# Holding sample-state and weight loads until the last convolution result has landed, in a fused hybrid GLA/convolution layer

## The edit

On TensorE and ScalarE the sixth gate group, `gb(6)`, goes ahead of the sums over the channels. ScalarE gets a one-column `Ln` behind it, into a spare column, ahead of its wait for the sums. GpSimd's queue loads its slabs `GB1`, `ZB0`, `ZB1` in steps 1, 3, 5 instead of 0, 2, 4. `WB0` (step 6 before) and the first eight sample states are issued once the last `cv` move of the half has landed, four states ahead of `WB0` and four behind it. The first four states are used after `zb` group 5 instead of 3.

```diff
@@ TensorE
             gb(4)
             gb(5)
+            gb(6)
 
             for b, (c0, n) in enumerate(STB[hf]):
                 p = ps.take(pe, "stat", hf, b)
...
                 ps.give(("stat", hf, b), v_var, hf, b)
-            gb(6)
             if hf == 0:
...
                     fm("zb", g_zb, (hf, c), f"ZB{c // 4}", c % 4 * 128, hT, b, a_zb, hf, c, b)
-                if hf == 0 and c in (3, 7):
-                    for q in range(c - 3, c + 1):
+                if hf == 0 and c in (5, 7):
+                    for q in range(4) if c == 5 else range(4, 8):
                         sample_q(q)
@@ ScalarE
-            for c in (2, 3, 4, 5):
+            for c in (2, 3, 4, 5, 6):
                 for b in range(nb):
                     gb(c, b)
+            A(out=small[:, 108:109], in_=epsb, func=AF.Ln)
             for b, (c0, n) in enumerate(STB[hf]):
                 act.wait_ge(*g_stat.ge(hf, b))
                 for i in range(2):
                     ins = A(out=meanb[64 * i:64 * i + 64, c0:c0 + n], in_=ps.of("stat", hf, b)[0:64, 0:n], func=AF.Copy, scale=1.0 / D)
                 ins.then_inc(*a_mean.up(hf, b))
-            for b in range(nb):
-                gb(6, b)
@@ GpSimd
-                if j % 2 == 0:
-                    load_slab(at(("GB1", "ZB0", "ZB1", "WB0")[j // 2]))
+                if j in (1, 3, 5):
+                    load_slab(at(("GB1", "ZB0", "ZB1")[j // 2]))
 
             def load_s0b(q):
-                pool.wait_ge(*(g_so.ge(q - 8) if q >= 8 else g_conv.ge(0, 7, 1)))
-                if q == 0:
+                if q >= 8:
+                    pool.wait_ge(*g_so.ge(q - 8))
+                elif q == 0:
                     pool.wait_ge(*o_hs.ge(7))
-                if q == 7:
                     pool.wait_ge(*e_cv[2].ge(0, 6))
                 pool.dma_start(out=S0b[q % 8][:], in_=sgla[q]).then_inc(*e_s0b[q % 8].up(q))
-            if hf == 0:
-                for q in range(8):
+            pool.wait_ge(*e_cv[3].ge(hf, 7))
+            if hf == 0:
+                for q in range(4):
+                    load_s0b(q)
+            load_slab(at("WB0"))
+            if hf == 0:
+                for q in range(4, 8):
                     load_s0b(q)
             load_slab(at("WB1"))
             if hf == 0:
```

## The program it belongs to

```python
def hybrid_layer(x, p, s0, conv_buf, ...):
    h = rmsnorm(x, g_pre)
    q, k, v, z_a, r, glu_in, z_b, g_a, g_b = jnp.split(h @ w_in, SPLIT_POINTS, axis=-1)
    ...
    o, s_new = gla_chunked(q, k, v, log_a, s0)          # s0: the states of the samples
    y_a = (rmsnorm(o, g_gla) * jax.nn.silu(z_a)) @ w_a_out
    glu_a, glu_g = jnp.split(glu_in, 2, axis=-1)
    u = glu_a * jax.nn.sigmoid(glu_g)
    cv, new_buf = causal_dwconv(u, conv_buf, w_dw, b_dw)   # width 31, per channel
    cv = jax.nn.silu(layernorm(cv, g_ln, b_ln))            # mean and variance over channels
    y_b = (cv * jax.nn.silu(z_b)) @ w_b_out
    merged = jax.nn.sigmoid(g_a) * y_a + jax.nn.sigmoid(g_b) * y_b
    x = x + merged @ w_o
    x = x + jax.nn.sigmoid(x @ w_pg) * (p @ w_pe)
    return x, s_new, new_buf
```

## Where the time went without the edit

| What | Value |
|---|---|
| time, median of 3 runs | 912.02 us (907.83 to 915.31) |
| the profiled execution's own time | 914.17 us |
| its span (slowest core, core 7) | 913.1 us |
| spans of the 8 cores | 885.6 to 913.1 us |
| granted TensorE clock, core 7 | 0.972 |
| TensorE matmuls busy | 847.5 us (93%) |
| VectorE / ScalarE / GpSimd busy | 510.0 / 403.6 / 151.1 us |
| DMA, mean rate | 126 GB/s |
| slab, median from issue to landing | 12.8 us |
| `S0b` state, the same | 8.6 us |
| piece of `rep`, first half, the same | 2.8 us |
| piece of `cv`, first half, the same | 7.1 us |

### Profiler output for the unedited kernel

How to read it: one execution, slowest core, us unless ns; L and a number is a source line. 1 busy time by engine, 2 the same in 40 slices (tenths; PEclk the granted TensorE clock), 3 DMA queues, 4 the chain that set the end, 5 groups by cost and what they waited for, 6 DMA issues and landing times.

```text
span 913.1 us, 17044 instructions; the slowest of 8 cores (885.6 to 913.1 us)
## 1 busy us (share of the span) xinstructions
PE 847.5 (93%) x5832; PEld 488.1 (53%) x5832; DVE 510.0 (56%) x839; ACT 403.6 (44%) x818; POOL 151.1 (17%) x238
## 2 busy tenths in 40 slices
PE   4799999977977999999999999999997989999995
PEld 1346667756754666665544444455664434444542
DVE  3759305655632942746578683267583484245568
ACT  2466444634645712452346743356573750210244
POOL 2300101212120010220057001012112000000045
PEclk9999999989998999999999999999998999999998
DMA  8946754767491289895453869766476239983004
GB/s 220 176 77 93 104 89 61 107 94 99 67 165 25 47 155 192 169 242 107 119 125 146 143 172 191 198 154 101 92 123 140 67 109 202 215 167 94 1 24 161
DMA packets 66487, 114.91 MB, mean 126 GB/s; under 512 B 42386, under 2 KB 46610, under 8 KB 60259
## 3 DMA queue, kind: packets, MB, share of 16 engines
q0 software_dynamic: 13776, 59.02, 41.1%
q1 hardware_dynamic: 52628, 54.81, 20.6%
HBM read 145.96 MB, written 19.65 MB: 181 GB/s over the span
## 4 chain that ended last, share of the span: by engine, by line
PE 70%; DMA 11%; SPq 10%; DVE 4%; issue 3%; ACT 1%; POOL 0%; DVEq 0%; ACTq 0%; POOLq 0%
PE ps L322 35%; PE ps L345 18%; PE ps L333 6%; SPq L1490 5%; SPq L1500 5%; DMA rep<-ur 5%; PE ps L425 3%; DMA gss<-Sout 3%; DMA cv<-co 2%; PE pst L372 2%; DMA slab<-wslab 2%; PE ps L723 2%; PE ps L625 1%; DVE Sout L1054 1%; ACT co L850 1%
## 5 line engine op out<-in xcount | busy, mean ns | idle before, releaser
L322 PE MATMUL ps<-hA,slab 128*128 128x384 bf16 (+1 forms) x1344 | 212.1, 317 | 2.7 <-ACT zr L925 2.0
L322 PE MATMUL ps<-hB,slab 128*128 128x512 bf16 x896 | 201.1, 382 | 5.0 <-DVE Sout L1054 5.0
L322 PEld LDWEIGHTS ps<-hA,slab 128*128 128x128 bf16 x1344 | 130.0, 98 | 77.8 <-issue 5.1
L322 PEld LDWEIGHTS ps<-hB,slab 128*128 128x128 bf16 x896 | 87.7, 99 | 107.6 <-issue 10.1
L1322 POOL DMA_DIRECT2D slab<-wslab x48 | 27.9, 583 | 362.0 <-PE ps L322 235.3
L425 PE MATMUL ps<-rep,wc 128*128 128x128 bf16 x640 | 53.7, 234 | 19.4 <-DMA rep<-ur 18.3
L1152 DVE TENSOR_TENSOR ur<-sg,ps 128x384 bf16<-128x384 bf16 (+2 forms) x40 | 23.2, 581 | 85.0 <-PE ps L322 85.0
L1326 POOL TENSOR_SCALAR small<-small 128x1 f32<-128x1 f32 (+3 forms) x51 | 28.9, 566 | 224.1 <-ACT on L883 168.0
L425 PEld LDWEIGHTS ps<-rep,wc 128*128 128x128 bf16 x640 | 51.7, 108 | 21.0 <-issue 20.8
L345 PE MATMUL ps<-slab,x1T 128*128 128x512 bf16 x256 | 58.5, 379 | 0.0
L322 PE MATMUL ps<-za,slab 128*128 128x384 bf16 (+2 forms) x320 | 58.3, 342 | 0.0
(11 more groups left out here) (185 smaller groups left out, 1302.5 us busy)
## 6 DMA issues: line engine op xcount, KB each, us to landing
slab<-wslab POOLq DMA_DIRECT2D x48, 1024.0 KB, 12.8
xt<-x_p SPq DMA_DIRECT2D x16, 512.0 KB, 12.2
S0f<-sgla SPq DMA_DIRECT2D x16, 512.0 KB, 7.2
gss<-Sout SPq DMA_DIRECT2D x16, 512.0 KB, 6.1
y_p<-xt SPq DMA_DIRECT2D x15, 512.0 KB, 2.7
xa<-x_p SPq DMA_DIRECT2D x8, 512.0 KB, 15.3
S0b<-sgla POOLq DMA_DIRECT2D x16, 256.0 KB, 8.6
xb<-x_p SPq DMA_DIRECT2D x8, 512.0 KB, 15.0
```

What stands on the lines that cost most here:

```text
L322: ins = pe.matmul(p[:, 0:n], lhsT=sl[:, k * 512 + off:k * 512 + off + 128], rhs=src[:, k, c0:c0 + n], start=(k == 0), stop=(k == 7))
```

## On the chip

New time over old: 0.9682, so faster.

The changed kernel takes 885.35 us, median of 4 runs, against 913.66 us for 4 runs of the kernel before. The ratio is 0.9682, 95% interval 0.9625 to 0.974: about 29 us less, where 901 us (891 to 911) was forecast.

A forecast was written before the change was run, and what follows sets the result against it. The prediction took TensorE to set the pace, held up by data that has to land. Its terms gave 912.0 - 10.3 - 2 = 899.7 us, with 901 us likeliest and a range of 891 to 911 us.

The forecast's parts named there:

- the wait ahead of the first half's sums: End of the first half: TensorE's wait for the squares goes entirely once the states are held, 10.3 us.
- a shorter way behind them: From sums to `zr`, both halves: ScalarE's early table load and gate group shorten its way, 2 us, an estimate.
- nothing for the slabs: `rep` moves, both halves: collisions change places, one perhaps saved in the second half, one perhaps added in step 1, zero counted.
- transfers that crowd elsewhere: No place named: a little left for such transfers, taking the sum of 899.7 us to a likeliest 901 us.
- The filler and the early table load: Around the sums, both halves: 2 us allowed, as ScalarE's way shortens but TensorE loses filler work and may meet full banks.
- The price of a piece, 7.1 us: Last `cv` pieces of the first half: usually land 7.1 us after issue, so by about 268.1 us with states held.
- the mean wait, 4.6 us: TensorE's waits for `rep` over both halves: the mean per collision, 18.3 / 4 = 4.6 us, was expected to stay.
- The row of 18.3 us in four waits: TensorE, both halves: its waits for `rep` in the profile before, 18.3 us in four, taken as the collisions' cost.

The follow-up runs named there:

- the tail changes alone: The changed kernel with its four slabs back on steps 0, 2, 4 and 6, held states, gate group and `Ln` kept: 895.74 us, ratio 0.9873 to the kernel before.

## Review

### Why the forecast fell short of the gain

The forecast was 901 us from 912: 10.3 us for the wait ahead of the first half's sums, 2 us for a shorter way behind them, nothing for the slabs, and 1.3 us kept back for transfers that crowd elsewhere. The kernel ran at a ratio of 0.968, some 29 us faster. The direction and the first two terms held; the nothing for the slabs was the miss.

**The wait ahead of the sums: right in size, its cause only in part.** It was put down to eight sample states that move beside the last `cv` pieces. With the states held until those pieces had landed, and slabs `GB1` to `WB0`, gate group and `Ln` as before, the kernel ran at 0.990 of the time before, 9.1 us less. The wait, 9.0 to 12.0 us on the eight cores before, was gone on all, and the stretch from the last convolution to the end of the sums fell from 31.5 to 19.4 us in the mean of the cores. That is more than the 10.3 us wait, because the sums had also run at the low clock: 5.7 us before, 3.9 after. On core 7 of the kernel before the granted clock was 0.50 from 278.9 to 282.0 us, the first part of the sums; on core 3 of the changed kernel it was 1.00 from 264 to 268 us.

But the states were not alone. In the kernel before, the slab `WB1` was issued behind them at 261.25 us and landed at 277.55 us, 0.3 us before the squares started. Holding the states holds this slab too, since it stands behind them in the queue. With the slabs `WB0` and `WB1` held and the states as early as before, the same stretch fell to 23.6 us and the wait to 1.3 to 5.3 us. `WB0` had landed at 254.7 us, as the first of the last `cv` pieces were issued (254.38 us), so by the traces this part is `WB1`'s; no run moved `WB1` alone. The price of a piece, 7.1 us, was itself a median over such collisions: with states and slabs held the last eight landed in a median of 2.0 to 2.1 us on the eight cores, against 9.0 to 12.1 us before. So the squares were ready 7.7 us ahead of TensorE, where the forecast had 3.4 us.

**The filler and the early table load: right in size, by the traces.** They were allowed 2 us. The runs with them and without them, the states held in both, differ by 2.4 us (0.9873 and 0.99 of 906.4 us), less than the interval of either. The traces are finer: from the end of the sums to the first `yb` group, over both halves and without the moved gate group, those two took 72.1 and 74.8 us in the mean of the cores, and the changed kernel and the kernel before 71.9 and 73.9 us. Moving the gate group hid nothing in the first half, since the squares were ready 7.7 us before TensorE came for them; the shorter way is behind the sums. The table load of 1.28 us, which ScalarE made at 288.58 us behind its copies of the sums on core 7 before, stands at 264.33 us on core 3 after, ahead of them.

**The slabs, counted as zero: wrong, and half of the gain.** The step that failed was that the collisions of slabs with `rep` moves would change places and their sum would stay: one slab less in the second half would save one, and a new collision on step 1 would cost it again. The first part is right. With the slabs on steps 0, 2, 4 instead of 1, 3, 5 and all else as changed, the kernel ran at 0.9716 against the 0.9682 of the odd steps, intervals overlapping. The balance is wrong on both sides. Step 1 cost nothing on any core: in the changed kernel the time from one convolution to the next over that step was 12.6 us in the first half and 11.1 us in the second on all eight cores, as in the kernel before. And the slab taken out, `WB0` of step 6, was the dearest of the four: where only its place differed, the kernels were 14.2 us apart. In the second half it was issued at 678.53 us, while the last `rep` pieces went out, and TensorE waited 5.5 us for them:

```profile
675.76 5.70 SPq L1490 DMA_DIRECT2D rep<-ur  x8
...
678.53 0.61 POOL L1322 DMA_DIRECT2D slab<-wslab  x1
...
689.69 4.42 PE L425 MATMUL ps<-rep,wc 128*128 128x128 bf16 x40 [5.54 <-DMA rep<-ur]
```

(timelines of the kernel before). Eight kernels were profiled, four with `WB0` on step 6 (the one before, and those with the tail changes alone, with the states held alone, and with `WB0` put back into the changed one) and four with it held. TensorE waited for `rep` 19 to 25 times on the eight cores of each of the first four, and 12 times in each of the other four, slabs on odd steps or even. Over the four kernels that load `WB0` on step 6, the last step of the second half took over 12 us on 26 of 32 cores; over the four that hold it, on none, 9.7 us at most. The last step of the first half did so on 14 of 32 cores (none of them in the kernel before) against none. The eight steps of both halves together took 183.2 us in the mean of the first four and 175.1 us in the mean of the other four, and by parity alone no less on odd steps than on even ones (176.3 against 173.9 us with `WB0` held).

**The main cause, stated outright:** bulk loads no longer move beside small moves that TensorE waits for, and the dearest of them was the weight slab `WB0` on step 6. Two kernels on one chip that differ only in where `WB0` is issued ran at 0.9873 (0.9803 to 0.9942) and 0.9716 (0.9657 to 0.9776) of the kernel before, 14.2 us apart (the intervals allow some 6 to 22 us); in the one profiled execution of each they are 9.6 us apart. Putting `WB0` back alone made the changed kernel run at 0.9874 of the time before, where it had run at 0.9682. Holding it in the kernel before, with `WB1` behind it, gave 0.986 (0.9753 to 0.9967), 12.7 us less. The held states, with `WB1` again, are the second cause with 9.1 us, and 2.4 us are left for the gate group and early table load. On one chip these are three edits made one after the other, so their sum, 9.1 + 2.4 + 14.2 = 25.7 us, is by construction the whole gain of the changed kernel with its slabs on even steps. Each term is good to several us, and in another order `WB1` would be counted with `WB0` and not with the states.

**The price of a collision was set too low.** The forecast used the mean wait, 4.6 us. Here a wait also left the clock low for the work behind it. The convolution after the wait above took 4.42 us for 40 matmuls, at a granted clock of 0.50 from 689.7 to 694.1 us; in the changed kernel's chain the same 40 take 2.25 us, at a clock of 1.00:

```profile
668.63 2.25 PE ps L425 x40
```

In the first half a step without a collision takes 12.6 us, and the fourth gap between convolutions in the changed kernel takes 18.0 to 19.2 us on the four cores that collide there, with 14.3 to 14.4 us for the next: 7 to 8 us a collision.

**The slowest core was read as if it were every core.** The row of 18.3 us in four waits is core 7's. Core 0 of the same trace waits 7.5 us and core 3 waits 4.8 us for `rep`. So part of the gain may lie in how unlucky the worst core can be. In the kernel before, its eight steps of the first half took 103.2 us where four cores took 88.9 us; in the kernels with `WB0` held, each profiled once, none took over 97.1 us. Why these cores and not others collide was not tried.

### What to carry to other kernels

Before pricing the place of a bulk load, count how many bulk loads share the stretch with small moves that an engine waits for. Here a load that could wait for the last of them was best held until that had landed, and moving the same loads by one step was worth little. Look also at what stands behind a held load in its queue: with `WB0` held in the kernel before, `WB1` was held too, and both went out from 261.21 us after 15.51 us of waiting. So an edit that moves one load may move two. Price a collision as the wait plus what the clock of 0.50 adds behind it, for the wait on core 7 above 5.5 us and 4.42 - 2.25 = 2.2 us, and look at every core's waits: here the slowest core before had four waits for `rep`, others one.

### What the runs showed of the hardware

In these runs bulk loads on GpSimd's queue slowed small moves on SyncE's queue several times over. Pieces of 36 KB landed in a median of 2.1 us where nothing large moved beside them and in 7.9 us beside the states and slabs.

TensorE's granted clock fell to 0.50 during waits of 10.3 and 5.5 us and was still there when work was back. The busy time by stretch on core 7 of the kernel before (us, then busy of PE, PEld, DVE, ACT, POOL, granted clock, DMA share, GB/s):

```profile
262.00:272.00 10.00, 6.52 (x43) 3.97 (x41) 1.74 (x4) 2.84 (x6) 0.00 (x0) 0.99 1.10 175
272.00:282.00 10.00, 3.21 (x28) 2.86 (x30) 0.79 (x2) 0.81 (x2) 0.00 (x0) 0.50 0.47 93
282.00:292.00 10.00, 10.00 (x81) 5.97 (x78) 3.22 (x6) 6.62 (x13) 0.00 (x0) 1.00 0.00 0
...
678.50:690.00 11.50, 5.68 (x40) 3.46 (x41) 10.26 (x17) 5.79 (x18) 4.11 (x4) 0.92 0.89 165
690.00:700.00 10.00, 10.00 (x65) 6.61 (x64) 0.69 (x1) 4.91 (x15) 0.58 (x1) 0.75 0.41 101
```

The same view of the slowest core of the changed kernel, around its sums and around its last step of the second half:

```profile
264.00:274.00 10.00, 10.00 (x96) 6.31 (x90) 3.31 (x7) 9.25 (x19) 0.00 (x0) 1.00 1.03 160
...
664.00:676.00 12.00, 12.00 (x97) 7.31 (x96) 9.99 (x15) 7.40 (x24) 4.63 (x2) 1.00 0.46 96
```

Shorter stretches of the kernel before, on the same core, part the values that the rows above mix. TensorE stopped at 268.5 us and had work again at 278.79 us; the clock was 1.00 up to 270 us, 0.95 from 270 to 272 us, 0.50 from 272 to 282 us, 0.99 from 282 to 284 us and 1.00 from there to 292 us. Around the other wait it was 1.00 from 680 to 684 us, 0.88 from 684 to 689.6 us, 0.50 from 689.7 to 694.1 us, 0.75 from 694.1 to 696 us and 1.00 from 696 to 700 us. The clock records of all eight cores of this trace hold no value but 0.50 and 1.00, so the 0.92 and the 0.75 of the long stretches are means of parts at either.
